# An encoder layer's first token tile: shifted before the weight pieces are split, and multiplied piece by piece

## The chip, the cores and the metric

The kernel runs on one core of a Trainium2 chip. The metric is the device time of one execution in microseconds (us). Before the change it was 2879.99 us, the median of three runs (2879.08 to 2881.88).

## The reference

The reference computes one encoder layer for two requests, one of 512 tokens and one of 1024 tokens, 1024 features each. What matters here is its beginning:

```
mod = silu(c) @ w_ada + b_ada                      # shift, scale and gate, one row per request
h = rmsnorm(x, norm1_w) * (1.0 + sc1) + sh1
proj = h @ w_in                                    # 1024 x 1696
cq, ckv, kr, z, xbc, dt_raw = split(proj)          # 416 latents, 512 z, 768 xbc, 16 dt
```

After it come latent attention and a bidirectional state-space scan on these columns, an output projection, a second modulated norm, and an expert layer in which each of 16 experts takes its top tokens (it fills the last two thirds of the time). Nothing after `h @ w_in` of the first two token tiles is touched by the change.

## The kernel before

The program is a row of stages; the first is `inputs`. It works on 12 tiles of 128 tokens in 6 pairs. TensorE multiplies float32 data as a sum of products of rounded parts: each operand is split into a high part (ScalarE copies it into a rounded type) and a low part (VectorE subtracts the high part from the full value), and each product is high x high, high x low and low x high. For a token tile the split is `high(t)` and `low(t)`, for the weight `w_in` it is `weight(i)` on both engines, in seven pieces: pieces 0 to 6 are rows 0-255 of the latent and z columns, rows 256-511 of them, the 16 dt columns of all rows, rows 512-767, rows 768-1023, and two halves of the 768 xbc columns. Semaphores `w_high` and `w_low` count finished pieces, so each engine's order of pieces is fixed by hand, as is all other work: every engine has its own written-out list.

For a tile, `stats(t)` on ScalarE makes the reciprocal root mean square (Square with accumulation, Ln, Exp; L761 to L768), `normalise(t)` on VectorE applies it (L964), `turn(t, half)` on TensorE transposes it (L1260), `shift(t)` applies scale and shift of the modulation (four of the eight 128-column blocks on ScalarE, L777, four on VectorE, L975) into the buffer `full`, `high(t)` (L789) and `low(t)` (L983) split it, and then TensorE makes the token-major products `nat(t)` (latents and dt, 432 columns into one bank) and `zed(t)` (z, 512 columns into another), each 8 blocks of 3 matmuls (L1270). `take_nat(t)` (L804, L805) and `take_z(t)` (a Silu, L811) on ScalarE empty the banks. After tiles 0 and 1 TensorE does `channels(0)`: the xbc columns of the pair in six groups `xbc(0, c)`, with `turn(2, 0)`, `turn(2, 1)`, `turn(3, 0)` and `turn(3, 1)` behind the first four.

The buffer `full` lies on the same memory as weight piece 0, so before the change the shift of tile 0 waits until piece 0 has been split (`w_low` 1) on both engines. ScalarE's list is: stats of tiles 0 and 1, pieces 0 and 1, shift 0, piece 2, high 0, piece 3, shift 1, piece 4, high 1, piece 5, take_nat(0), piece 6, stats 2 and 3, take_z(0), take_nat(1), take_z(1), then shift and high of tiles 2 and 3. In `take_nat(1)` ScalarE waits until the latents of tile 0 have been stored (`nat_out`). The store is on SP's queue (`store_nat`, L672), behind `store_carry(0)` (L702, L705), which waits for a cleared buffer (`carry_zero`); VectorE clears it (L1179) after it has split piece 6. Tables for Exp and Ln are loaded by hand, with `act.preload_act_table_set("natural_log_exp_and_others")`, at L753, at L898 and later; the table for Silu is loaded by the compiler where a Silu needs it.

Of the kernel before, what the change touches and what calls it, by code (L numbers as in the profile page):

```python
# [22 lines left out]
ACT = mybir.ActivationFunctionType  # L23
AX_X = mybir.AxisListType.X
F32 = mybir.dt.float32
# [3 lines left out]
P = 128  # L29
D = 1024  # L30
KD = D // P
T_OF = (512, 1024)
NT = sum(T_OF) // P
# [11 lines left out]
DIN = DT0 + 2 * NS  # L45
# [231 lines left out]
F_SOFT, F_W, F_NAT, F_Z, F_DOUT = 8984, 9176, 9216, 9632, 10144  # L277
F_SB, F_BTZ, F_CARRY, F_STEPS, F_DTR, F_APOS = 10240, 12032, 12544, 13056, 13312, 13376
F_KJUNK, F_KT4, F_KSS = F_XC, F_XC + 1024, F_XC + 768
F_SLAB, F_RAW_NZ, F_RAW_X = 2048, (10240, 2048, 3904), (6144, 10240)  # L280
FRONT = 13392


E_FULL, E_XB0 = 0, 1024
# [261 lines left out]
def inputs(core, A):  # L546
# [2 lines left out]
    hT, w_hi, w_lo = core.h_parts, *core.w_in  # L549
    x = [A.at(F_X + D * j, D) for j in range(2)]  # L550
    E = core.early
    full, junk = E.at(E_FULL, KD, P), E.at(E_FULL, D)
    xb = [E.at(E_XB0, KC, 260), A.at(F_XB1, KC, 260)]
    xc = [A.at(F_X if p == NPAIR - 1 else F_XC, KC, 256) for p in range(NPAIR)]
    xct = [A.at(F_XCT + KC * P * j, KC, P) for j in range(2)]
# [15 lines left out]
    raw_x = [A.at(at, 4, CONV) for at in F_RAW_X]  # L571
    raw_dt = E.at(E_RAW_DT, KD, 16)
    pieces = [(slice(2 * i, 2 * i + 2), raw_nz[i], ((0, 0, Z0), (L_Z, Z0, X0))) for i in range(4)]
    pieces.insert(2, (slice(0, KD), raw_dt, ((L_DT, 0, 16),)))
    pieces += [(slice(4 * i, 4 * i + 4), raw_x[i], ((L_X, 0, CONV),)) for i in range(2)]
    rows = [E.at(E_MODT + P * b, P) for b in range(2)]
    ss, lnv, rstd = (core.small(f"in_{n}", [P, 2]) for n in ("ss", "ln", "rstd"))
# [50 lines left out]
    def late_half(t):  # L628

        return b_T if t > 1 else b_S3  # L630
# [4 lines left out]
    with nc.Block() as block:  # L635
        @block.sync
        def _(sp):
# [8 lines left out]
            def load_nz(i, piece):  # L646
                sp.dma_start(raw_nz[i], w_in[:, 2 * i:2 * i + 2, 0:X0]).then_inc(piece_in[piece], 16)
# [4 lines left out]
            load_slab(SLABS - 1)  # L652
            load_tile(sp, x[1], x_of, 1, 0, x_in[1])
            load_nz(0, 0)
            sp.dma_start(raw_dt, w_in[:, :, DT0:DIN]).then_inc(piece_in[2], 16)
            load_nz(1, 1)
            sp.wait_ge(rows_mm, 1)
            load_nz(2, 3)
            load_nz(3, 4)
            sp.wait_ge(rows_mm, 2)  # L660
            sp.dma_start(raw_x[0], w_in[:, 0:4, X0:DT0]).then_inc(piece_in[5], 16)
            sp.wait_ge(w_low, 2)
            sp.dma_start(raw_x[1], w_in[:, 4:8, X0:DT0]).then_inc(piece_in[6], 16)

            def load_x(t):
# [83 lines left out]
        def _(act):  # L749
# [6 lines left out]
            def stats(t):  # L756
                if has(t):
                    j = t % 2
                    act.wait_ge(x_in[j], 16 * (t // 2) + 16)
                    act.wait_ge(low_done, t // 2 * 2)  # L760
                    nc.scalar.activation(w_lo[:, 0, 0:D] if t < 2 else junk, x[j], ACT.Square, accum_out=ss[:, j:j + 1]).then_inc(x_order, 1)  # L761
                    act.wait_ge(x_order, 2 * t + 1)
                    nc.scalar.activation(lnv[:, j:j + 1], ss[:, j:j + 1], ACT.Ln, bias=core.eps[:, 0:1],
                                         scale=1.0 / D).then_inc(x_order, 1)
                    act.wait_ge(x_order, 2 * t + 2)
                    if t > 1:
                        act.wait_ge(xn_ready, t - 1)
                    nc.scalar.activation(rstd[:, j:j + 1], lnv[:, j:j + 1], ACT.Exp, scale=-0.5).then_inc(rstd_done, 1)  # L768

            def shift(t):  # L770
                if has(t):
                    r = request(t)
                    act.wait_ge(mod_ready, 1)
                    act.wait_ge(turned, 2 * t + 1)
                    act.wait_ge(low_done, t)
                    for k in range(4):
                        ins = nc.scalar.activation(full[:, k, :], b_T[:, k * P:(k + 1) * P], ACT.Identity,  # L777
                                                   bias=core.mod[:, k, r:r + 1], scale=core.scale1[:, k, r:r + 1])
                    ins.then_inc(sh_act, 1)

            def high(t):
                if has(t):
                    p = t // 2
                    act.wait_ge(sh_act, t + 1)
                    act.wait_ge(sh_dve, t + 1)
                    if p > 1:
                        act.wait_ge(z_mm, 2 * p - 2)
                        act.wait_ge(xbc_mm, 3 * p - 3)
                    nc.scalar.activation(hT[p % 2][:, :, 0, t % 2 * P:t % 2 * P + P], full, ACT.Copy).then_inc(high_done, 1)  # L789

            def weight(i):
                ks, src, parts = pieces[i]
                act.wait_ge(piece_in[i], 16)
                for at, lo, hi in parts:
                    ins = nc.scalar.activation(w_hi[:, ks, at:at + hi - lo], src[:, :, lo:hi], ACT.Copy)
                ins.then_inc(w_high, 1)

            def take_nat(t):
                act.wait_ge(nat_mm, t + 1)
                if t:  # L800
                    act.wait_ge(nat_out, 16 * t)
                if t > 3:
                    act.wait_ge(soft_v, t // 2 - 1)
                nc.scalar.activation(nat_s, b_N[:, 0:NAT], ACT.Copy)  # L804
                nc.scalar.activation(dtr[t // 2 % 2][:, t % 2, :], b_N[:, L_DT:L_DT + 16], ACT.Copy).then_inc(nat_free, 1)  # L805

            def take_z(t):
                act.wait_ge(z_mm, t + 1)
                if t:
                    act.wait_ge(z_out, 16 * t)  # L810
                nc.scalar.activation(z_s, b_Z, ACT.Silu).then_inc(z_free, 1)  # L811
# [63 lines left out]
            stats(0)  # L875
            stats(1)
            weight(0)
            weight(1)
            act.wait_ge(w_low, 1)
            shift(0)  # L880
            weight(2)
            high(0)
            weight(3)
            shift(1)
            weight(4)
            high(1)
            weight(5)
            take_nat(0)
            weight(6)
            stats(2)  # L890
            stats(3)
            take_z(0)
            take_nat(1)
            take_z(1)
            for t in (2, 3):
                shift(t)
# [56 lines left out]
        def _(dve):  # L953
# [12 lines left out]
            def shift(t):  # L966
                if has(t):
                    r = request(t)
                    dve.wait_ge(turned, 2 * t + 2)
                    if t == 0:  # L970
                        dve.wait_ge(w_low, 1)
                    elif t == 1:
                        dve.wait_ge(low_done, 1)
                    for k in range(4, KD):
                        ins = nc.vector.tensor_scalar(full[:, k, :], late_half(t)[:, (k - 4) * P:(k - 3) * P],  # L975
                                                      core.scale1[:, k, r:r + 1], core.mod[:, k, r:r + 1], ALU.mult, ALU.add)
                    ins.then_inc(sh_dve, 1)

            def low(t):
                if has(t):  # L980
                    dve.wait_ge(high_done, t + 1)
                    high = hT[t // 2 % 2][:, :, 0, t % 2 * P:t % 2 * P + P]
                    nc.vector.tensor_tensor(hT[t // 2 % 2][:, :, 1, t % 2 * P:t % 2 * P + P], full, high.bitcast(F32),  # L983
                                            ALU.subtract).then_inc(low_done, 1)

            def weight(i):
# [173 lines left out]
            order.link(mod_columns(nc, core, core.ps[5 + (SLABS - 1) % 2], SLABS - 1))  # L1160
            modulated_gain(nc, core, order, "norm1", core.scale1, KD)
            dve.sem_inc(mod_ready, 1)
            normalise(1)
            weight(0)
            shift(0)
            weight(1)
            weight(2)
            low(0)
            weight(3)
            shift(1)  # L1170
            weight(4)
# [72 lines left out]
        def _(pe):  # L1244
# [16 lines left out]
                                                 core.ident)  # L1261
                    mm.then_inc(turned, 1)

            def terms(out, pairs, first=False):

                for k in range(KD):
                    if first:
                        pe.wait_ge(w_low, (3, 3, 4, 5)[k // 2])
                    for n, (a, b) in enumerate(pairs(k)):
                        mm = nc.tensor.matmul(out, a, b, start=(k == 0 and n == 0), stop=(k == KD - 1 and n == 2))  # L1270
                return mm
# [18 lines left out]
            def by_token(t, out, cols):  # L1290
                high, low = (hT[t // 2 % 2][:, :, part, t % 2 * P:t % 2 * P + P] for part in range(2))
                return terms(out, lambda k: ((high[:, k, :], w_hi[:, k, cols]), (high[:, k, :], w_lo[:, k, cols]),
                                             (low[:, k, :], w_hi[:, k, cols])), t == 0)

            def nat(t):
                if t < 2:
                    pe.wait_ge(high_done, t + 1)
                    pe.wait_ge(low_done, t + 1)
                if t:
                    pe.wait_ge(nat_free, t)  # L1300
                by_token(t, b_N[:, 0:L_Z], slice(0, L_Z)).then_inc(nat_mm, 1)

            def zed(t):
                if t:
                    pe.wait_ge(z_free, t)
                by_token(t, b_Z, slice(L_Z, L_X)).then_inc(z_mm, 1)

            def decays(q):
# [63 lines left out]
            rows_to_columns(SLABS - 1)  # L1372
            for half in range(2):
                turn(1, half)
            for t in range(2):
                nat(t)
                zed(t)
            channels(0)
            for p in range(1, NPAIR):
                a = 2 * p  # L1380
# [1958 lines left out]
```

## Time and profile before

| what | value |
|---|---|
| runs, median (lowest, highest) | 2879.99 us (2879.08, 2881.88) |
| profiled execution, own time | 2879.51 us |
| its span | 2877.7 us |
| TensorE busy | 2750.4 us, 96% |
| VectorE, ScalarE, GpSimd busy | 75%, 53%, 8% |
| mean granted TensorE clock | 0.984 |

The span is the time from the first to the last instruction of the profiled execution. Busy time counts an engine's own work, not its waits. [...] Each engine runs its own list in order, so in a timeline a gap in one engine's rows is a wait, and the name in brackets is what ended it. In the rows PE is TensorE, DVE is VectorE, ACT is ScalarE and SPq is the queue that issues the transfers.

### The profile page before, as it was taken

Reading aid. Unit: us, or ns where it says so; the run is one execution under the profiler, and the core shown is the slowest. Engines: PE = TensorE matmul, PEld = TensorE weight load, DVE = VectorE, ACT = ScalarE, POOL = GpSimd, SP = SyncE. Lnnn points to the kernel's source line nnn. Section 1 sums busy time; section 2 is a strip of 40 time slices with the busy share of each in tenths; the row PEclk is TensorE's granted clock in tenths of the full one; section 3 lists DMA queues with packets and bytes.
Section 4 is the critical chain, followed back from the end, with each engine's and each line's share of the span. In section 5 each row is a group of like instructions: output and inputs, shape, how many; then the busy total and the mean of one; then the engine's idle time right before and its main releaser. Section 6 shows DMA issues by size and latency. Waiting matters only on the chain.

```text
span 2877.7 us, 50423 instructions
## 1 busy us (share of the span) xinstructions
PE 2750.4 (96%) x17762; PEld 2394.0 (83%) x17762; DVE 2154.4 (75%) x4120; ACT 1520.2 (53%) x2869; POOL 237.4 (8%) x222
## 2 busy tenths in 40 slices
PE   6999888999989959999999999999999999999997
PEld 5989555666668849999999999999999999999995
DVE  3565887767765687887878878878878878778786
ACT  4443546454453345555555555555555556555554
POOL 0000421211200000000000000000000000000001
PEclk8999999999999979999999999999999999999999
DMA  7121312122145346867767767767768677677674
GB/s 270 66 69 57 127 38 76 53 106 99 57 148 212 147 170 233 253 219 257 235 228 245 249 217 254 253 214 260 233 230 266 215 246 248 224 246 252 215 234 176
DMA packets 359353, 546.65 MB, mean 190 GB/s; under 512 B 14608, under 2 KB 287760, under 8 KB 359248
## 3 DMA queue, kind: packets, MB, share of 16 engines
q1 hardware_dynamic: 352304, 520.88, 52.9%
q0 software_dynamic: 6944, 24.38, 4.0%
q8 instruction: 65, 1.06, 0.1%
q14 instruction: 40, 0.33, 0.0%
HBM read 493.51 MB, written 51.71 MB: 189 GB/s over the span
## 4 chain that ended last, share of the span: by engine, by line
PE 56%; DVE 4%; issue 2%; ACT 1%; DVEq 0%; ACTq 0%
PE banks L3208 24%; PE banks L3221 16%; PE banks L3209 11%; PE banks L3181 4%; DVE weights_low L2974 1%; PE banks L3148 1%; DVE h_or_keys_or_sums L3065 1%; DVE weighted L3020 1%; DVE hidden L3075 0%; ACT h_or_keys_or_sums L2922 0%; DVE hidden_parts L3077 0%; DVE hidden_parts L3080 0%; DVE keys_or_w_out L3114 0%; DVE slab_down L3121 0%; DVE weighted L3023 0%
## 5 line engine op out<-in xcount | busy, mean ns | idle before, releaser
L3208 PE MATMUL banks<-rowsT_parts,weights_high 128*128 128x384 f32 x4096 | 1214.0, 359 | 12.3 <-DVE hidden_parts L3080 7.8
L3209 PE MATMUL banks<-rowsT_parts,weights_low 128*128 128x192 f32 x4096 | 1026.8, 251 | 0.0
L3209 PEld LDWEIGHTS banks<-rowsT_parts,weights_low 128*128 128x128 f32 x4096 | 781.9, 191 | 22.2
L3208 PEld LDWEIGHTS banks<-rowsT_parts,weights_high 128*128 128x128 f32 x4096 | 770.5, 188 | 22.5 <-DVE hidden_parts L3080 10.5
L2974 DVE TENSOR_TENSOR weights_low<-keys_or_w_out,weights_high 128x1024 fp32r<-128x1024 f32 x512 | 603.7, 1219 | 1.4 <-ACT weights_high L2896 1.4
L2896 ACT ACTIVATE weights_high<-keys_or_w_out 128x1024 fp32r<-128x1024 f32 x512 | 523.6, 1049 | 22.0 <-PEq L2356 22.0
L3065 DVE TENSOR_TENSOR h_or_keys_or_sums<-banks,h_or_keys_or_sums 128x192 f32<-128x192 f32 x512 | 181.7, 355 | 317.3 <-ACT h_or_keys_or_sums L2922 317.3
L2922 ACT ACTIVATE h_or_keys_or_sums<-banks 128x192 f32<-128x192 f32 x512 | 164.9, 322 | 452.8 <-PE banks L3181 333.6
L3221 PE MATMUL banks<-weights_high,hidden_parts 128*128 128x512 f32 x1536 | 403.9, 391 | 0.0
L3221 PEld LDWEIGHTS banks<-weights_high,hidden_parts 128*128 128x128 f32 x1536 | 283.5, 188 | 56.2
L2974 DVE TENSOR_TENSOR weights_low<-slab_down,weights_high 128x1024 fp32r<-128x1024 f32 x256 | 311.6, 1217 | 0.0
L2896 ACT ACTIVATE weights_high<-slab_down 128x1024 fp32r<-128x1024 f32 x256 | 262.3, 1049 | 0.0
L2930 ACT ACTIVATE silu_gate<-h_or_keys_or_sums 128x192 f32<-128x192 f32 x256 | 92.4, 361 | 230.8 <-DVE h_or_keys_or_sums L3065 230.8
L3181 PE MATMUL banks<-weights_low,hidden_parts 128*64 128x512 f32 x512 | 200.6, 393 | 0.0
L2869 POOL DMA_INDIRECT residual<-weighted,rows_out x30 | 47.0, 1568 | 1572.3 <-DVE weighted L3023 1572.3
L2073 PE MATMUL banks<-keys_or_w_out,attention 96*128 96x512 f32 x320 | 162.2, 614 | 7.6 <-DVE arena_attend L1999 4.3
L3221 PE MATMUL banks<-weights_low,hidden_parts 128*128 128x512 f32 x512 | 157.7, 389 | 0.0
L1810 ACT ACTIVATE arena_attend<-banks 128x512 f32<-128x512 f32 (+1 forms) x96 | 50.4, 525 | 168.9 <-PE banks L2086 168.7
L2626 PE MATMUL banks<-w_out_high,mixed_parts 128*128 128x512 f32 x384 | 127.2, 399 | 0.2 <-DVE w_out_low L2514 0.2
L1864 DVE TENSOR_REDUCE mix_top<-banks 128x1 f32<-128x1024 f32 (+1 forms) x96 | 100.2, 1043 | 27.0 <-PE banks L2073 26.9
L2086 PEld LDWEIGHTS banks<-masks,arena_attend 128*128 128x128 f32 x640 | 74.6, 141 | 53.0 <-issue 29.6
L1270 PE MATMUL banks<-w_in_high,h_parts 128*128 128x512 f32 (+1 forms) x384 | 117.6, 383 | 0.9 <-DVE h_parts L983 0.9
(377 smaller groups left out, 3660.5 us busy)
## 6 DMA issues: line engine op xcount, KB each, us to landing
keys_or_w_out<-w_gate SPq DMA_DIRECT2D x128, 1024.0 KB, 5.6
keys_or_w_out<-w_up SPq DMA_DIRECT2D x128, 1024.0 KB, 7.1
slab_down<-w_down SPq DMA_DIRECT2D x128, 1024.0 KB, 4.8
arena_attend<-w_ada SPq DMA_DIRECT2D x8, 2048.0 KB, 7.6
attention<-ssd_tiles SPq DMA_DIRECT2D x12, 992.0 KB, 8.9
ssd_tiles<-arena_inputs SPq DMA_DIRECT2D x24, 256.0 KB, 2.0
mixed<-attention SPq DMA_DIRECT2D x12, 512.0 KB, 2.9
residual<-arena_output SPq DMA_DIRECT2D x12, 512.0 KB, 2.6
```

Of the source, the lines that this page charges most:

```text
L1270: mm = nc.tensor.matmul(out, a, b, start=(k == 0 and n == 0), stop=(k == KD - 1 and n == 2))
L1864: nc.vector.tensor_reduce(top[:, h % 2:h % 2 + 1], core.banks[:, h % 2 * 1024:h % 2 * 1024 + keys_n], AX_X, ALU.max).then_inc(topped, 1)
L2073: mm = nc.tensor.matmul(core.banks[:, h % 2 * 1024 + k0:h % 2 * 1024 + k0 + 512], qT[j][0:DQK, h, :], kT[0:DQK, h, k0:k0 + 512], start=Tru ...
L2626: mm = nc.tensor.matmul(core.ps[6 * j + half], a, b[:, k, cols], start=(k + n == 0), stop=(k == 7 and n == 2))
L2896: nc.scalar.activation(like(n, w_hi), unit_of(raw, n), ACT.Copy).then_inc(unit_hi, 1)
L2922: nc.scalar.activation(sums[:, kind, fc % 2], core.ps[2 * (fc % 2) + kind][:, CT:2 * CT], ACT.Copy).then_inc(low_out, 1)
L2974: nc.vector.tensor_tensor(like(n, w_lo), unit_of(raw, n), like(n, w_hi[:].bitcast(F32)), ALU.subtract).then_inc(unit_lo, 1)
L3065: nc.vector.tensor_tensor(sums[:, kind, fc % 2], core.ps[2 * (fc % 2) + kind][:, 0:CT], sums[:, kind, fc % 2], ALU.add).then_inc(sum_done, 1)
L3181: return nc.tensor.matmul(y_banks[1][0:CAP[0], cols], h_parts[:, fc, prompt_hi], w_lo[:, UNITS.index((2, fc)), cols], start=False, stop=en ...
L3208: nc.tensor.matmul(out[:, 0:2 * CT], w_hi[:, u, block], x[:, k, :], start=k == 0, stop=False)
L3209: mm = nc.tensor.matmul(out[:, 0:CT], w_lo[:, u, block], x[:, k, 0:CT], start=False, stop=k == KD - 1)
L3221: mm = nc.tensor.matmul(y_banks[b][:, cols], h_parts[:, fc, tokens], w[:, u, cols], start=step == 0 and first, stop=step == STEPS - 1 and ...
```

## The change

The shift of tile 0 no longer shares memory with piece 0: it has a buffer of its own at F_FULL. Both shifts of tile 0 come directly after the modulation on VectorE and after piece 0 on ScalarE. The dt columns become piece 1 instead of piece 2. TensorE multiplies the first tile in `first_tile`: per block of rows it makes the three products of the 432 columns and then the three of the 512 columns, and it waits for the weight pieces one after the other. On ScalarE `take_z(0)` and `take_nat(1)` change places with their neighbours. `nat` and `zed` lose the special cases for tile 0.

```diff
+F_FULL = 12096
-    full, junk = E.at(E_FULL, KD, P), E.at(E_FULL, D)
+    full, junk = [A.at(F_FULL, KD, P), *(E.at(E_FULL, KD, P) for _ in range(NT - 1))], E.at(E_FULL, D)
-    pieces.insert(2, (slice(0, KD), raw_dt, ((L_DT, 0, 16),)))
+    pieces.insert(1, (slice(0, KD), raw_dt, ((L_DT, 0, 16),)))
...
-            sp.dma_start(raw_dt, w_in[:, :, DT0:DIN]).then_inc(piece_in[2], 16)
-            load_nz(1, 1)
+            sp.dma_start(raw_dt, w_in[:, :, DT0:DIN]).then_inc(piece_in[1], 16)
+            load_nz(1, 2)
...
-            sp.wait_ge(w_low, 2)
+            sp.wait_ge(w_low, 3)
             sp.dma_start(raw_x[1], w_in[:, 4:8, X0:DT0]).then_inc(piece_in[6], 16)
...
@@ ScalarE
             weight(0)
+            shift(0)
             weight(1)
+            high(0)
+            weight(2)
+            weight(3)
             act.wait_ge(w_low, 1)
-            shift(0)
-            weight(2)
-            high(0)
-            weight(3)
             shift(1)
             weight(4)
             high(1)
             weight(5)
             take_nat(0)
+            take_z(0)
             weight(6)
+            take_nat(1)
             stats(2)
             stats(3)
-            take_z(0)
-            take_nat(1)
             take_z(1)
@@ VectorE, shift(t)
-                    if t == 0:
-                        dve.wait_ge(w_low, 1)
-                    elif t == 1:
+                    if t == 1:
                         dve.wait_ge(low_done, 1)
@@ VectorE
             dve.sem_inc(mod_ready, 1)
+            shift(0)
             normalise(1)
             weight(0)
-            shift(0)
             weight(1)
+            low(0)
             weight(2)
-            low(0)
             weight(3)
             shift(1)
             weight(4)
@@ TensorE
-                    if first:
-                        pe.wait_ge(w_low, (3, 3, 4, 5)[k // 2])
...
+            def first_tile():
+                pe.wait_ge(high_done, 1)
+                pe.wait_ge(low_done, 1)
+                for k in range(KD):
+                    if k % 2 == 0:
+                        pe.wait_ge(w_low, k // 2 + 2)
+                    high, low = (hT[0][:, k, part, 0:P] for part in range(2))
+                    for bank, done, cols in ((b_N[:, 0:L_Z], nat_mm, slice(0, L_Z)), (b_Z, z_mm, slice(L_Z, L_X))):
+                        for n, (a, b) in enumerate(((high, w_hi), (high, w_lo), (low, w_hi))):
+                            mm = nc.tensor.matmul(bank, a, b[:, k, cols], start=k + n == 0, stop=k == KD - 1 and n == 2)
+                        if k == KD - 1:
+                            mm.then_inc(done, 1)
...
-            for t in range(2):
-                nat(t)
-                zed(t)
+            first_tile()
+            nat(1)
+            zed(1)
             channels(0)
```

## Rows read from the trace of the kernel before

**Rows 1.** The page, busy time, share of the span and instructions of each engine
```profile
PE 2750.4 (96%) x17762; PEld 2394.0 (83%) x17762; DVE 2154.4 (75%) x4120; ACT 1520.2 (53%) x2869; POOL 237.4 (8%) x222
```

**Rows 2.** TensorE by stretch: stretch, length, busy us, granted clock, DMA share, GB/s
```profile
32.00:36.00 4.00, 0.17 (x1) 0.71 1.03 412
47.00:47.50 0.50, 0.50 (x3) 0.66 1.05 426
50.00:60.00 10.00, 10.00 (x49) 1.00 0.19 68
```

**Rows 3.** Timeline 32 to 42 us: start, duration, engine, line, out<-in, count [idle before, releaser]
```profile
32.49 1.84 ACT L795 ACTIVATE w_in_high<-h_or_keys_or_sums 128x832 fp32r<-128x832 f32 x2 [0.77 <-DMA h_or_keys_or_sums<-w_in]
32.61 0.17 DVE L264 TENSOR_TENSOR scale<-scale,cols 128x16 f32<-128x16 f32 x1
32.95 0.75 DVE L964 TENSOR_SCALAR arena_inputs<-arena_inputs,in_rstd 128x1024 f32<-128x1024 f32 x1 [0.16 <-DVE scale L264]
34.37 2.16 DVE L990 TENSOR_TENSOR w_in_low<-h_or_keys_or_sums,w_in_high 128x832 fp32r<-128x832 f32 x2 [0.67 <-ACT w_in_high L795]
35.31 1.84 ACT L795 ACTIVATE w_in_high<-arena_inputs 128x832 fp32r<-128x832 f32 x2 [0.98 <-DMA arena_inputs<-w_in]
36.64 1.37 DVE L975 TENSOR_SCALAR h_or_keys_or_sums<-banks,scale,mod 128x128 f32<-128x128 f32 x4
37.06 1.49 ACT L777 ACTIVATE h_or_keys_or_sums<-banks,mod,scale 128x128 f32<-128x128 f32 x4
...
38.43 0.32 ACT L795 ACTIVATE w_in_high<-h_or_keys_or_sums 128x128 fp32r<-128x128 f32 x1
38.63 1.06 ACT L789 ACTIVATE h_parts<-h_or_keys_or_sums 128x1024 fp32r<-128x1024 f32 x1
...
38.69 1.94 PE L1260 MATMUL banks<-masks,arena_inputs 128*128 128x128 f32 x8 [6.53 <-ACT h_or_keys_or_sums L777]
...
40.19 1.23 DVE L983 TENSOR_TENSOR h_parts<-h_or_keys_or_sums,h_parts 128x1024 fp32r<-128x1024 f32 x1
...
41.51 0.70 PE L1270 MATMUL banks<-w_in_high,h_parts 128*128 128x432 f32 x1 [0.88 <-DVE h_parts L983]
```

**Rows 4.** Timeline of TensorE: two matmuls of nat(0), the second of nat(1), the first of channels(0)
```profile
42.01 0.56 PE L1270 MATMUL banks<-w_in_low,h_parts 128*128 128x432 f32 x1
...
43.09 0.56 PE L1270 MATMUL banks<-w_in_low,h_parts 128*128 128x432 f32 x1
...
54.70 0.36 PE L1270 MATMUL banks<-w_in_low,h_parts 128*128 128x432 f32 x1
...
64.75 0.40 PE L1270 MATMUL banks<-h_parts,w_in_high 128*128 128x256 f32 x2
```

**Rows 5.** Timeline 49 to 61 us, ScalarE and the store of the latents on SP
```profile
49.14 0.52 ACT L804 ACTIVATE arena_inputs<-banks 128x416 f32<-128x416 f32 x1 [0.44 <-PE banks L1270]
...
49.62 2.79 ACT L795 ACTIVATE w_in_high<-arena_inputs 128x3072 fp32r<-128x3072 f32 x1
...
52.28 1.07 ACT L761 ACTIVATE h_or_keys_or_sums<-arena_inputs 128x1024 f32<-128x1024 f32 x1
...
55.62 1.28 ACT L811 ACT_TABLE_LOAD   x1
...
56.92 0.60 ACT L811 ACTIVATE arena_inputs<-banks 128x512 f32<-128x512 f32 x1
...
58.01 0.45 SPq L672 DMA_DIRECT2D latents<-arena_inputs  x1
...
60.13 0.52 ACT L804 ACTIVATE arena_inputs<-banks 128x416 f32<-128x416 f32 x1 [2.61 <-DMA latents<-arena_inputs]
```

**Rows 6.** Waits of the SP queue, 0 to 110 us: us in total, times, longest us
```profile
SPq L702 <- DVE arena_inputs L1179: 15.6, 1, 15.6
```

**Rows 7.** Timeline of TensorE: turn(2, 0) and turn(2, 1)
```profile
67.57 0.60 PE L1260 MATMUL banks<-masks,arena_inputs 128*128 128x128 f32 x4
...
70.85 0.60 PE L1260 MATMUL banks<-masks,arena_inputs 128*128 128x128 f32 x4
```

More of the change, by code:

```diff
@@ L776, in shift @@
                     for k in range(4):
-                        ins = nc.scalar.activation(full[:, k, :], b_T[:, k * P:(k + 1) * P], ACT.Identity,
+                        ins = nc.scalar.activation(full[t][:, k, :], b_T[:, k * P:(k + 1) * P], ACT.Identity,
                                                    bias=core.mod[:, k, r:r + 1], scale=core.scale1[:, k, r:r + 1])
@@ L788, in high @@
                         act.wait_ge(xbc_mm, 3 * p - 3)
-                    nc.scalar.activation(hT[p % 2][:, :, 0, t % 2 * P:t % 2 * P + P], full, ACT.Copy).then_inc(high_done, 1)
+                    nc.scalar.activation(hT[p % 2][:, :, 0, t % 2 * P:t % 2 * P + P], full[t], ACT.Copy).then_inc(high_done, 1)
             def weight(i):
@@ L969, in shift @@
                     dve.wait_ge(turned, 2 * t + 2)
-                    if t == 0:
-                        dve.wait_ge(w_low, 1)
-                    elif t == 1:
+                    if t == 1:
                         dve.wait_ge(low_done, 1)
                     for k in range(4, KD):
-                        ins = nc.vector.tensor_scalar(full[:, k, :], late_half(t)[:, (k - 4) * P:(k - 3) * P],
+                        ins = nc.vector.tensor_scalar(full[t][:, k, :], late_half(t)[:, (k - 4) * P:(k - 3) * P],
                                                       core.scale1[:, k, r:r + 1], core.mod[:, k, r:r + 1], ALU.mult, ALU.add)
@@ L982, in low @@
                     high = hT[t // 2 % 2][:, :, 0, t % 2 * P:t % 2 * P + P]
-                    nc.vector.tensor_tensor(hT[t // 2 % 2][:, :, 1, t % 2 * P:t % 2 * P + P], full, high.bitcast(F32),
+                    nc.vector.tensor_tensor(hT[t // 2 % 2][:, :, 1, t % 2 * P:t % 2 * P + P], full[t], high.bitcast(F32),
                                             ALU.subtract).then_inc(low_done, 1)
@@ L1262, in turn, with terms @@
                     mm.then_inc(turned, 1)
-            def terms(out, pairs, first=False):
+            def terms(out, pairs):
                 for k in range(KD):
-                    if first:
-                        pe.wait_ge(w_low, (3, 3, 4, 5)[k // 2])
                     for n, (a, b) in enumerate(pairs(k)):
@@ L1292, in by_token @@
                 return terms(out, lambda k: ((high[:, k, :], w_hi[:, k, cols]), (high[:, k, :], w_lo[:, k, cols]),
-                                             (low[:, k, :], w_hi[:, k, cols])), t == 0)
-            def nat(t):
[L1296 to L1300, printed above, removed]
+                                             (low[:, k, :], w_hi[:, k, cols])))
+            def first_tile():
[10 more added lines that the diff above has]
+                            mm.then_inc(done, 1)
+            def nat(t):
+                if t == 1:
+                    pe.wait_ge(high_done, 2)
+                    pe.wait_ge(low_done, 2)
+                pe.wait_ge(nat_free, t)
                 by_token(t, b_N[:, 0:L_Z], slice(0, L_Z)).then_inc(nat_mm, 1)
             def zed(t):
-                if t:
-                    pe.wait_ge(z_free, t)
+                pe.wait_ge(z_free, t)
                 by_token(t, b_Z, slice(L_Z, L_X)).then_inc(z_mm, 1)
```

## The prediction

> **What bounds the kernel now.** I read the page first: TensorE is busy 96% of the span [rows 1], so a change elsewhere counts only where it moves TensorE. The edit lies in the first 80 us, so I then read TensorE by stretch. From 50 us on it is full at the full clock [rows 2]; before 41.5 us it mostly waits. The matmuls of tile 0 start at 41.51, ended by VectorE's `low(0)` [rows 3]. From there every microsecond by which TensorE gets earlier or later stays in the total, because nothing idles behind it. Third, I read ScalarE and SP from 49 to 61 us [rows 5, 6], because the diff reorders ScalarE there.
>
> **Part 1, the start of tile 0 (removes a wait).** The modulation is ready at 32.61 + 0.17 = 32.78, and VectorE's next instruction starts at 32.95 [rows 3]. The durations of [rows 3] in the new order give, on VectorE: shift 0 1.37 (to 34.3), normalise(1) 0.75 (35.0), piece 0 2.16 (37.2), the dt piece 0.3 (taken like ScalarE's 0.32). On ScalarE: piece 0 ends at 34.33, shift 0 1.49 (35.7), dt 0.32 (36.0), high 0 1.06 (36.9). Consecutive instructions overlap by about 0.1 us. So `low(0)` starts behind the dt piece at 37.2 to 37.3 and ends at 38.4, against 41.42 before: the first matmul starts at 38.5, **3.0 us earlier**. The transposes of tile 1 (1.94 us [rows 3]) can start at 35.8 and end at 37.7, beside this.
>
> **Part 2, the first tile on TensorE.** Tile 1's 48 matmuls, the same work at the full clock, go from 54.5 (one matmul before the row at 54.70) to 64.75, 10.25 us or 1.28 per block of rows [rows 4]. At the half clock three matmuls of 432 columns take 43.09 - 42.01 = 1.08, and three of 512 in proportion 1.28, so 2.36 per block. The clock is at half from about 33.7 us and rose at 47.35, that is 5.8 us after uninterrupted work began at 41.5 [rows 2, 3]. With the same 5.8 us it would rise at 44.3: 2.5 blocks by then, 5.5 blocks at 1.28 behind it, end at 51.3. The pieces are ahead: piece 2 (rows 256-511; its data landed by 35.31 [rows 3]) has its low part at 40.9, piece 3 at 43.0, piece 4, behind shift 1, at 46.4, and the pairs of blocks need them at about 43.2, 46.3 and 48.8. Tile 0 ends at 51.3 against 54.5 before. Then `nat(1)` waits for `take_nat(0)`, which used to be long over: the latents' last matmul now lies only 0.7 us ahead of the tile's end, the copies take about 0.6 [rows 5], so 0.2 us is lost. **TensorE is 3.0 us early at tile 1**, and stays so to the end of `xbc(0, 0)`: 64.6 instead of 67.57 [rows 7].
>
> **Part 3, what the new ScalarE order delays (moves work).** `take_z(0)` now stands ahead of piece 6, and `take_nat(1)` ahead of the stats of tile 2. Before, piece 6 began at 49.62. Now ScalarE waits for z of tile 0 (51.3 plus about 0.2), loads the Silu table (1.30 from start to start) and runs the Silu (0.60) [rows 5]: piece 6 starts at 53.3, **3.7 us later**. Its matmuls come at 61.8 and are not touched. But VectorE's piece 6 and its clearing of the carry buffer follow, SP waits for the latter [rows 6], and only behind the carry stores does it issue the store of the latents at 58.01; `take_nat(1)` waited for that store until 60.13 [rows 5]. From piece 6's end on ScalarE (52.41) to 60.13 is 7.7 us, all of it fixed, so `take_nat(1)` starts at 56.1 + 7.7 = 63.8. Before, the stats of tiles 2 and 3 had been made during this wait; now they are queued behind it, and `normalise(2)`, `turn(2, 0)` and `shift(2)` wait for them.
>
> The stats of both tiles took 55.62 - 52.28 = 3.34 us [rows 5] with no table load inside, because the Silu came after them. Now a Silu stands on either side. No row shows an Ln behind a Silu without a load by hand, so the number of added loads is bounded: at least 2 (one set with Ln and Exp, and Silu's back), at most 5 (one for each Ln, each Exp, and Silu's). I take 5: the set with both functions is named by hand at every place where the kernel needs it, and no such line stands here, so I assume that the compiler, which places a load for one function at a time, takes a set for that function alone. One load is 1.30 us [rows 5]. At 5: stats 2 from 64.4, its root at 64.4 + 1.7 + 2.6 = 68.7, normalised at 69.5; stats 3 done at 64.4 + 3.34 + 5.2 = 72.9; Silu's load 1.30, Silu 0.60, `shift(2)` 1.49: 76.3. `turn(2, 0)` starts at 69.5 and `turn(2, 1)` at 76.3 against 70.85 [rows 7]: **5.4 us late**.
>
> Between them lies `xbc(0, 1)`, 70.85 - 67.57 - 0.60 = 2.7 us [rows 7]. TensorE stands still from 64.6 to 69.5; at 32 us the clock had fallen during a shorter pause [rows 2], so this group runs at half clock, about 5.2 us, ending at 75.6 at the latest: under the wait that ends at 76.3. Behind `turn(2, 1)` tiles 2 and 3 follow their old chain and the 5.4 us stay.
>
> [...]
>
> **Part 4, edits at nothing.** dt as piece 1: the same instructions. Waiting for `w_low` 3 delays the load of piece 6's data by 0.8 us (40.10 to 40.9); that data is needed at 53.3 instead of 49.6. If it were late, it would add one for one. The extra buffer has no instruction.
>
> **The sum.** -3.0 (start, clock, tile 0, take_nat wait), then +8.4 at `turn(2, 0)` and `turn(2, 1)`: **+5.4 us**. The profiled execution took 2879.51, close to the median 2879.99; I put it on the median: **2885.4 us**. About 0.2% (5.8 us) is what a measurement of this kernel can tell from no change, so my forecast is slower in mechanism but just inside that bound.
>
> **Rivals.**
> 1. Two added loads. [...] In numbers of rows: root of tile 2 at 67.4, `turn(2, 0)` 68.2, `shift(2)` ends at 76.3 - 3.9 = 72.4. `xbc(0, 1)` at half clock from 69.2 may then outlast it, by up to 2 us. +1.5 to +3.4, say +2.0: 2882.0. For it: nothing in the code forbids it. Against it: the lines by hand.
> 2. The gain is kept (the other side, not slower). If ScalarE passes `take_nat(1)` in time, with its stats done before TensorE's 64.6, the start's 3.0 us remain: 2877.0. It decides by the store: it must land before about 59 instead of 63.8. Against it: [rows 6], the carry stores stand ahead, and the 2.61 us wait at 60.13 [rows 5] is the same wait already.
> 3. Clock. If the clock comes back with the first stretch of transposes and matmuls, at 40.5, tile 0 ends 1.6 us earlier, and with it the whole chain: +3.8, 2883.8. If TensorE is instead still or again at half clock after 76.3, since it stood still for a microsecond ahead of it, 5.8 us of such work lose up to 2.7: +8.1, 2888.1. For it: [rows 2]; against it: the uninterrupted `xbc(0, 1)` of over 5 us, as long as what brought the clock back at 47.35.
>
> **How the numbers follow.** Forecast with five loads, +4.5 to +6.5: 0.48. Two (or three) loads: 0.17. Clock early with five loads: 0.12. Clock still low behind the wait: 0.13. Gain kept: 0.06. The rest, 0.04, anything larger. Within 0.2% lie rival 1, the early clock, the kept gain, and two thirds of the forecast: 0.66. Slower by over 0.2%: a third of the forecast, the low clock and some of the rest, 0.31. Faster by over 0.2% would need 5.8 us where the start yields 3.0: 0.03. The range from 2880.5 to 2888.2 leaves out the kept gain and the far ends.
>
> **What would show it.** The first L1270 row at 38.5; tile 0's end near 51.3; piece 6's L795 (3072 wide) at 53.3; L804 of tile 1 released by the latents' store at 63.8; table loads between L761 and L768; TensorE's L1260 idle twice, some 5 us ahead of 69.5 and up to 3 ahead of 76.3, released by L964 and L777. No idle TensorE between 50 and 80 us would make the prediction wrong in its main step.

## The result and the profile after

The changed kernel took 2886.1 us (median of 16 runs, 2883.46 to 2888.12), the kernel before, measured beside it, 2880.28 us (16 runs, 2879.04 to 2882.82). The ratio is 1.0019 with a 95% interval from 1.0012 to 1.0026: some 5.5 us slower. The profiled execution took 2884.45 us, its span is 2882.7 us.

The first view is the timeline of the changed kernel from 32 to 51 us, where the first tile is made (start, duration, engine, line, out<-in, count, and the idle time before it with what ended it). These rows answer [rows 3]. Lines have moved by a few: `shift` on VectorE is L974, `normalise` L965, `low` L982, the split of weights L989, `first_tile` L1301.

```profile
32.78 1.37 DVE L974 TENSOR_SCALAR arena_inputs<-banks,scale,mod 128x128 f32<-128x128 f32 x4 [0.16 <-DVE scale L264]
...
34.06 0.74 DVE L965 TENSOR_SCALAR arena_inputs<-arena_inputs,in_rstd 128x1024 f32<-128x1024 f32 x1
34.84 2.36 DVE L989 TENSOR_TENSOR w_in_low<-h_or_keys_or_sums,w_in_high 128x832 fp32r<-128x832 f32 x3
37.38 1.23 DVE L982 TENSOR_TENSOR h_parts<-arena_inputs,h_parts 128x1024 fp32r<-128x1024 f32 x1 [0.17 <-ACT h_parts L790]
...
38.71 0.70 PE L1301 MATMUL banks<-w_in_high,h_parts 128*128 128x432 f32 x1 [0.42 <-issue]
39.21 0.56 PE L1301 MATMUL banks<-w_in_low,h_parts 128*128 128x432 f32 x1
...
50.41 0.43 PE L1267 MATMUL banks<-w_in_high,h_parts 128*128 128x432 f32 x1
```

`shift(0)` on VectorE now follows the modulation at once, `low(0)` ends at 38.61, and the first matmul starts at 38.71 instead of 41.51. Tile 1's first matmul (L1267) starts at 50.41 instead of 54.5. So by 50 us TensorE is 4.1 us early, more than the 3.0 of the forecast, because of the clock. This is TensorE by stretch (stretch, length, busy us, granted clock as a share of the full one, DMA share, GB/s):

```profile
40.00:41.00 1.00, 1.00 (x4) 0.50 1.04 421
41.00:42.00 1.00, 1.00 (x6) 0.94 0.75 301
42.00:43.00 1.00, 1.00 (x6) 1.00 0.88 184
...
64.00:65.00 1.00, 0.00 (x0) 1.00 0.56 213
65.00:66.00 1.00, 0.00 (x0) 1.00 0.00 0
66.00:67.00 1.00, 0.00 (x0) 1.00 0.00 0
67.00:68.00 1.00, 0.00 (x0) 1.00 0.00 0
68.00:69.00 1.00, 0.83 (x5) 0.72 0.00 0
69.00:70.00 1.00, 1.00 (x7) 0.50 0.03 8
```

The 0.94 of the slice from 41 us puts the return of the clock at 41.1 us, 2.4 us after the matmuls began; in the profile of [rows 2] it took 5.8 us. The second half of these rows is what loses the gain: four full slices without a matmul, where the kernel before had none. What made TensorE wait stands in the timeline of ScalarE (L812 is the Silu, L796 piece 6, L805 `take_nat(1)`, L764 and L769 Ln and Exp) and of SP from 50 to 75 us, which answers [rows 5]:

```profile
50.28 1.28 ACT L812 ACT_TABLE_LOAD   x1
51.58 0.60 ACT L812 ACTIVATE arena_inputs<-banks 128x512 f32<-128x512 f32 x1
52.07 2.77 ACT L796 ACTIVATE w_in_high<-arena_inputs 128x3072 fp32r<-128x3072 f32 x1
62.57 0.52 ACT L805 ACTIVATE arena_inputs<-banks 128x416 f32<-128x416 f32 x1 [7.73 <-DMA latents<-arena_inputs]
...
64.22 1.28 ACT L764 ACT_TABLE_LOAD   x1
65.51 0.29 ACT L764 ACTIVATE in_ln<-in_ss,eps 128x1 f32<-128x1 f32 x1
65.83 1.28 ACT L769 ACT_TABLE_LOAD   x1
67.12 0.20 ACT L769 ACTIVATE in_rstd<-in_ln 128x1 f32<-128x1 f32 x1
...
68.38 1.28 ACT L764 ACT_TABLE_LOAD   x1
...
69.99 1.28 ACT L769 ACT_TABLE_LOAD   x1
...
71.50 1.28 ACT L812 ACT_TABLE_LOAD   x1
72.80 0.60 ACT L812 ACTIVATE arena_inputs<-banks 128x512 f32<-128x512 f32 x1
73.29 1.50 ACT L778 ACTIVATE h_or_keys_or_sums<-banks,mod,scale 128x128 f32<-128x128 f32 x4
```
```profile
59.58 0.35 SPq L703 DMA_DIRECT2D ssd_tiles<-arena_inputs  x1
59.97 0.43 SPq L706 DMA_DIRECT2D ssd_tiles<-arena_inputs  x1
60.45 0.46 SPq L673 DMA_DIRECT2D latents<-arena_inputs  x1
```

ScalarE stands still for 7.73 us ahead of `take_nat(1)`, released by the store of the latents, which SP issues at 60.45, behind the two stores of the carry (L703, L706). The stats of tiles 2 and 3, which used to fill this time, come behind it, with a table load ahead of every Ln and every Exp and one for the Silu behind them: five loads between `take_nat(1)` and `take_z(1)`, where there was none. In the kernel before, the same two Ln (L763) and two Exp (L768) came after the load by hand at L753 with no Silu between, and no load stands among them up to the Silu's at 55.62 [rows 5]. These are that load and the four, from its timeline of ScalarE:

```profile
6.04 1.28 ACT L753 ACT_TABLE_LOAD   x1
...
53.47 0.29 ACT L763 ACTIVATE in_ln<-in_ss,eps 128x1 f32<-128x1 f32 x1
53.80 0.20 ACT L768 ACTIVATE in_rstd<-in_ln 128x1 f32<-128x1 f32 x1
...
55.08 0.29 ACT L763 ACTIVATE in_ln<-in_ss,eps 128x1 f32<-128x1 f32 x1
55.40 0.20 ACT L768 ACTIVATE in_rstd<-in_ln 128x1 f32<-128x1 f32 x1
```

The two releases that TensorE then waits for, from its timeline (L1259 is `turn`), answer [rows 7]:

```profile
68.17 0.91 PE L1259 MATMUL banks<-masks,arena_inputs 128*128 128x128 f32 x4 [4.44 <-DVE arena_inputs L965]
...
74.85 0.66 PE L1259 MATMUL banks<-masks,arena_inputs 128*128 128x128 f32 x4 [1.64 <-ACT h_or_keys_or_sums L778]
```

`turn(2, 0)` is 0.6 us later than before and `turn(2, 1)` 4.0 us. From the first tile to there TensorE has no other wait that the kernel before had not.

### The profile page after: what moved, and what is told of

The parts are those of the page before. It is cut to its first block, busy times and chain, and to the rows that moved or that the text cites. A ratio compares the mean times of both kernels' runs of the same rounds, so it can differ in the third digit from the quotient of the medians.

```text
span 2882.7 us, 50427 instructions
## 1 busy us (share of the span) xinstructions
PE 2747.8 (95%) x17762; PEld 2392.2 (83%) x17762; DVE 2155.5 (75%) x4120; ACT 1527.2 (53%) x2874; POOL 236.4 (8%) x222
## 4 chain that ended last, share of the span: by engine, by line
PE 56%; DVE 4%; issue 2%; ACT 1%; DVEq 0%; ACTq 0%
PE banks L3216 24%; PE banks L3229 16%; PE banks L3217 11%; PE banks L3189 4%; DVE weights_low L2982 1%; PE banks L3156 1%; DVE h_or_keys_or_sums L3073 1%; DVE weighted L3028 1%; DVE hidden L3083 0%; ACT h_or_keys_or_sums L2930 0%; DVE hidden_parts L3085 0%; DVE hidden_parts L3088 0%; PE banks L2327 0%; DVE keys_or_w_out L3122 0%; DVE slab_down L3129 0%
## 5 line engine op out<-in xcount | busy, mean ns | idle before, releaser
L2007 DVE COPY arena_attend<-banks 128x512 f32<-128x512 f32 (+1 forms) x96 | 57.5, 599 | 79.1 <-PE banks L2094 79.1
```

## Experiments

All times are medians of a kernel's runs beside runs of the kernel before on the same chip; a ratio is to that kernel before. "Profile" is one execution of each.

**The changed kernel again (e0_after, e10_after_third).**

> The changed kernel itself once more, beside the others. My theory: the start gains 3 us (more where the clock comes back early, as in the first profile: tile 0 ended at 50.2 us instead of 51.3), and turn(2, 1) then waits for the chain take_z(0), piece 6, carry buffer, store of the latents, take_nat(1), stats with 5 added table loads. turn(2, 1) at 74.5 to 76.5 us (before: 70.85), time 1.0012 to 1.0026 of the kernel before. Rival (noise or placement of later stages): turn(2, 1) late by less than 3 us and the rest of the difference behind 340 us.

Measured: 2885.8 against 2880.63 us, ratio 1.0021 [1.0012, 1.0030]. `turn(2, 1)` at 74.97.

> The changed kernel for a third profile. Question: where the 1.5 us lie by which the median difference to before (5.5 to 5.8 us) exceeds the lateness of turn(2, 1) in the first two profiles (4.0 and 4.1). Theory: the clock came back early in those two (41.1 and 41.5 us); where it comes back at 43 to 45 us, tile 0 ends up to 1.8 us later and turn(2, 1) starts at 75.5 to 76.5. Rival: it is behind turn(2, 1), with 2807.9 us or more from there to the end again.

Measured: clock back at 42.1 us, `turn(2, 1)` at 74.85 again, 2883.0 us of span. It started its matmuls earlier (37.97), so the later clock cost nothing in the end. The rival finds its 2807.9 us or more (2808.2 us behind `turn(2, 1)`). The theory is not settled: the clock did not come back at 43 us or later in this profile. Profiles of the variants below with the same first tile bear on it. With the clock back at 41.1, 43.8 and 44.6 us (the changed kernel, e1_joint_table, e3_again) the Silu of `take_z(0)` starts at 51.58, 52.55 and 53.32. From there to `take_nat(1)` it is 11.0 us in all three profiles of the changed kernel and in that of e1_joint_table. So a clock that is back at 44.6 would put the changed kernel's `turn(2, 1)` some 1.7 us later, which is an estimate from these rows; no profile of the changed kernel shows it.

**One table for both functions (e1_joint_table).**

```diff
             weight(6)
+            act.preload_act_table_set("natural_log_exp_and_others")
             take_nat(1)
             stats(2)
```

> Changed kernel plus one table load by hand of the set that holds both Ln and Exp, placed behind piece 6, where ScalarE waits 7.7 us for the store of the latents anyway. My theory (the loads between the stats are on the path): L762 to L769 without loads, only Silu's load left on the path, 4 loads of 1.30 gone: shift(2) ends 5.2 us earlier, turn(2, 1) at 69.7 us if the clock holds during the remaining stall of 2 us ahead of turn(2, 0), to 71 if it falls. Time 1.0 us faster to 1 us slower than the kernel before, so 4 to 5 us faster than the changed kernel. Rival (loads are hidden, the store alone sets the end): less than 1.5 us faster than the changed kernel.

Measured: 2880.35 against 2880.63 us, ratio 1.0001 [0.9992, 1.0010], 5.4 us faster than the changed kernel measured beside it. Its ScalarE timeline:

```profile
53.04 2.77 ACT L796 ACTIVATE w_in_high<-arena_inputs 128x3072 fp32r<-128x3072 f32 x1
55.83 1.28 ACT L892 ACT_TABLE_LOAD   x1
63.52 0.52 ACT L805 ACTIVATE arena_inputs<-banks 128x416 f32<-128x416 f32 x1 [6.41 <-DMA latents<-arena_inputs]
...
65.18 0.30 ACT L764 ACTIVATE in_ln<-in_ss,eps 128x1 f32<-128x1 f32 x1
65.51 0.20 ACT L769 ACTIVATE in_rstd<-in_ln 128x1 f32<-128x1 f32 x1
...
67.48 1.28 ACT L812 ACT_TABLE_LOAD   x1 [0.16 <-issue]
```

One load, inside the wait, takes the place of four on the path. The store is still waited for (6.41 us), so TensorE still stands before `turn(2, 0)` (66.56), after which the clock falls (67.7) and `xbc(0, 1)` outlasts ScalarE: `turn(2, 1)` at 71.43. In this profile that is 3.4 us earlier than in the changed kernel's, less than the median shows, because the clock was back only at 43.8 and `take_nat(1)` starts 0.95 us later (63.52 against 62.57). From `take_nat(1)` to the start of `shift(2)` on ScalarE it is 5.75 us (69.27) instead of 10.72 (73.29). The four loads were on the path; the rival of hidden loads falls.

**The store ahead of the carry (e2_store_first).**

```diff
-            store_carry(0)
-            for t in range(2):
-                store_nat(t)
-                store_z(t)
+            store_nat(0)
+            store_z(0)
+            store_carry(0)
+            store_nat(1)
+            store_z(1)
```

> Changed kernel, but SP issues the stores of tile 0's latents and z ahead of the carry stores (which wait for VectorE's piece 6). My theory (take_nat(1) waits for the queue order on SP and for nothing else): L805 of tile 1 starts at about 55.5 us, right after its matmuls, instead of 62.57; the five loads remain, so turn(2, 0) is no longer late, and turn(2, 1) is at about 68 us. Time 2.5 to 3.5 us faster than the kernel before, 7 us faster than the changed one. Rival (the five loads alone make the loss): at most 3 us faster than the changed kernel, still not faster than before.

Measured: 2879.11 against 2880.63 us, ratio 0.9996 [0.9987, 1.0005]; 6.7 us faster than the changed kernel. Its timelines of ScalarE and TensorE:

```profile
54.19 0.52 ACT L806 ACTIVATE arena_inputs<-banks 128x416 f32<-128x416 f32 x1 [0.54 <-PE banks L1268]
...
62.37 0.60 PE L1260 MATMUL banks<-masks,arena_inputs 128*128 128x128 f32 x4
66.47 0.66 PE L1260 MATMUL banks<-masks,arena_inputs 128*128 128x128 f32 x4 [0.67 <-ACT h_or_keys_or_sums L779]
```

`take_nat(1)` follows its matmuls, and of the two waits of TensorE only the last 0.67 us of the second are left. The wait for the store was the order on SP and nothing else, and the rival, that the five loads alone make the loss, falls. Either repair alone brings the kernel back to the time before. The two overlap: taking four loads off the path is worth 5.4 us while the wait for the store stands (e1), and 2.2 us once it is gone (e3_both against this run). The median is 1 us short of what was expected; the profile, whose clock came back at 39.2 us, the earliest of all that fell in the first tile, is 2.5 us shorter than before's.

**Both repairs (e3_both, e3_again).**

> Changed kernel with both edits: the joint table by hand behind piece 6, and tile 0's stores ahead of the carry stores. My theory: no wait of TensorE but some 0.2 us from 38.7 us to turn(2, 1), which starts at 66.9 us where tile 0 ends at 50.2: 3.5 to 4.5 us faster than the kernel before (ratio 0.9985). Rival (a fixed part of the loss lies elsewhere, for instance in interleaving two banks): less than 2.5 us faster than before.

> The kernel with both repairs once more, as the measure for the two kernels built on it: 2876 to 2878, ratio 0.998 to 0.9995. In its profile turn(2, 1) at 66 to 68 us, depending on when the clock comes back (39 to 44 us in the four profiles so far of this first tile).

Measured: 2876.96 against 2880.63 us, ratio 0.9990 [0.9981, 0.9999], and the second time 2877.19 against 2880.24 us, 0.9988 [0.9979, 0.9997]. In the profiles `turn(2, 1)` starts at 67.61 and 68.54, the clock being back at 43.6 and 44.6, with no wait on TensorE ahead of it. This is the version to keep: 3 to 4 us faster than before and some 8 to 9 faster than the changed kernel.

**ScalarE's old order (e4_old_scalar_order).**

```diff
             take_nat(0)
-            take_z(0)
             weight(6)
-            take_nat(1)
             stats(2)
             stats(3)
+            take_z(0)
+            take_nat(1)
             take_z(1)
```

> Changed kernel with ScalarE's old order behind piece 5: take_nat(0), piece 6, stats 2, stats 3, take_z(0), take_nat(1), take_z(1); SP as in the changed kernel. My theory: no table loads between the stats and no wait for the store ahead of them, but zed(1) now waits for take_z(0): piece 6 to 53.1 us, stats to 56.4, Silu's load and Silu to 58.3, so TensorE idles some 3 us ahead of zed(1) (55.2) and nothing behind; turn(2, 1) at about 70 us, 1 us ahead of the kernel before. Time 2879 to 2880.5, ratio 0.9995 to 1.0000. Rival (the ScalarE order is innocent, the loss is in the first tile): as slow as the changed kernel, 1.0015 to 1.0025.

Measured: 2881.36 against 2880.24 us, ratio 1.0006 [0.9997, 1.0015]. The waits of TensorE, 30 to 110 us (line, releaser: us in total, times, longest):

```profile
PE banks L1259 <- DVE arena_inputs L965: 2.9, 1, 2.9
PE banks L1267 <- ACT arena_inputs L812: 2.7, 1, 2.7
```

The first is `turn(1)` as before; the second is the forecast wait of `zed(1)` for `take_z(0)`. The stats carry no loads, and `turn(2, 0)` doesn't wait. So the loss of the changed kernel is in ScalarE's new order (4 us of 5 are gone with it), but the old order turns the gain into another wait. The time was expected 1 to 2 us lower. In this profile the modulation was ready 1.0 us later than in that of e0_after (first matmul at 39.72 against 38.71) and the clock back only at 45.7; whether that holds for the other ten executions, whose median is as high, was not seen.

**Bank by bank (e5_bank_by_bank).** Both repairs, with the loops of `first_tile` exchanged.

```diff
-                for k in range(KD):
-                    ...
-                    for bank, done, cols in (...):
+                for bank, done, cols in (...):
+                    for k in range(KD):
+                        if k % 2 == 0 and done is nat_mm:
+                            pe.wait_ge(w_low, k // 2 + 2)
```

> The kernel with both repairs (joint table by hand, stores first), but the first tile bank by bank: all eight blocks of the 432 columns, each pair behind its piece, and then the 512 columns. It takes away the piece-by-piece part alone. My theory: the 432 columns then wait for piece 4's low part (46.5 us) and end at 47.7 to 48.5, the 512 columns add 5.55: tile 0 ends at 53.5 to 54 instead of 49 to 51, so 2.5 to 4 us slower than with both repairs, 2880 +- 1. Rival (the early shift alone brings the gain, interleaving nothing): within 1 us of the kernel with both repairs.

Measured: 2880.8 against 2880.24 us, ratio 1.0002 [0.9993, 1.0011], 3.6 us behind e3_again. Its TensorE timeline:

```profile
44.49 0.35 PE L1303 MATMUL banks<-w_in_high,h_parts 128*128 128x432 f32 x1
46.23 0.46 PE L1303 MATMUL banks<-w_in_high,h_parts 128*128 128x432 f32 x1 [1.39 <-DVE w_in_low L991]
...
53.06 0.36 PE L1269 MATMUL banks<-w_in_high,h_parts 128*128 128x432 f32 x1
```

The 432 columns run out of pieces at 44.8 us and wait 1.4 for piece 4, and tile 1 starts at 53.06, just ahead of the range expected. `turn(2, 1)` is at 69.38 in this profile, 0.8 to 1.8 us behind the two with both repairs; the medians are 3.6 and 3.8 us behind. Both say that the piece-by-piece order brings a part of the gain, by the medians nearly all of it; its size between 0.8 and 3.8 us is not settled by these runs.

**TensorE kept busy (e6_kept_busy, e7_kept_busier).** Added transposes of a mask, results unused, ahead of `turn(1)` (22, then 36) and, in the second, 10 behind it.

```diff
+            for _ in range(22):
+                nc.tensor.transpose(b_N[:, 0:P], core.masks[:, M_LE, :], core.ident)
             for half in range(2):
                 turn(1, half)
```

> The kernel with both repairs, and 22 transposes of a mask into an unused bank on TensorE between the last column of the modulation and the transposes of tile 1, where TensorE stands idle from 32 to 35.5 us; their results are thrown away. My theory (the clock falls for want of work there and costs 1 to 2.5 us of the first tile): granted clock 1.0 from 35 us on, tile 0 paced by the pieces (40.9, 43.0, 46.5) and done by 49.2 in every execution, 1 to 2 us faster than the kernel with both repairs, about 2875.5 to 2876. Rival (the clock falls all the same, or the added work delays turn(1)): no gain, or up to 1 us slower.

Measured: 2876.52 against 2880.24 us, ratio 0.9984 [0.9975, 0.9993], 0.7 us below e3_again, within the interval. The transposes ran at the full clock and were over at 33.5; TensorE then paused for 2.2 us ahead of `turn(1)` and for 1.3 ahead of the first tile, the clock fell at 37.3, in the second pause, and was back at 44.1.

> Both repairs, and more of the added transposes: 36 ahead of the transposes of tile 1 and 10 behind them, since with 22 the clock still fell at 37.3 us, after TensorE had stood idle from 33.5 to 35.7. My theory: TensorE is at work from 31 to 38 us almost without a gap, the granted clock stays 1.0 through the first tile, which is then paced by the pieces and ends at 49 us or a little after; 1 to 2 us faster than the kernel with both repairs (about 2875.5). Rival: the clock falls all the same before 44 us, or the added work, at half clock, pushes the first matmul behind 38.5: no gain or a loss of up to 2 us.

Measured: 2878.02 against 2879.97 us, ratio 0.9992 [0.9983, 1.0001]. In the profiled execution the clock does what was expected:

```profile
31.20 4.09 PE L1384 MATMUL banks<-masks 128*128 128x128 f32 x36
35.90 1.06 PE L1261 MATMUL banks<-masks,arena_inputs 128*128 128x128 f32 x8 [0.60 <-ACT arena_inputs L779]
36.80 1.25 PE L1388 MATMUL banks<-masks 128*128 128x128 f32 x10
38.26 0.44 PE L1303 MATMUL banks<-w_in_high,h_parts 128*128 128x432 f32 x1 [0.21 <-issue]
...
65.63 0.60 PE L1261 MATMUL banks<-masks,arena_inputs 128*128 128x128 f32 x4
```
TensorE in that stretch (stretch, length, busy us, granted clock, DMA share, GB/s):
```profile
30.00:66.00 36.00, 34.95 (x233) 1.00 0.64 239
```

The granted clock is 1.0 from 30 to 66 us and the span 2871.3 us, the shortest of all. But of the 11 timed runs only two (2873.1 and 2873.7) are of that kind; the other nine lie between 2877.6 and 2879.3. The median shows no gain over both repairs, so the expectation missed. The two have a mean granted clock of 0.989 and 0.988, the nine 0.984 to 0.986, so the nine were granted less of the clock. That this was in the first tile is likely but not shown, since only one execution was profiled.

**The kernel before again (e8_before_again, e9_before_third).**

> The kernel before once more, for a second profile. Question: how much of the difference between profiled spans is laid down by turn(2, 1). My theory: turn(2, 1) starts at 70 to 72 us, and from there to the end of the span it is 2806.5 to 2809 us, as in all profiles of the changed kernel and its variants (2806.6 to 2808.9). Rival (the change also costs something behind turn(2, 1)): 2806 or less again, as in the first profile of before (2806.85).

> The kernel before a third time, for a third profile: as for the second. turn(2, 1) at 70 to 72 us, 2806.5 to 2809 us from there to the end.

Measured: `turn(2, 1)` at 70.56 and 71.18, spans 2878.4 and 2878.1: 2807.8 and 2806.9 us behind it. With the first profiles there are three of either kernel. `turn(2, 1)` is late by 4.0 us in the mean, and from there to the end the changed kernel takes 2807.9, 2808.4 and 2808.2 us, the kernel before 2806.9, 2807.8 and 2806.9. The mean difference of 0.9 us appears between the attention and the output projection: the projection's first weight load starts at 853.2, 852.2 and 851.2 us before and at 858.0, 858.4 and 856.4 after. From 834 to 862 us the mean granted clock is 0.88 in the three profiles of before and in the third of the changed kernel, and 0.82 in its first two, the late ones: the clock was at half from about 840 to 843 us there, while TensorE worked. Single variants spread over more than 0.9 us (2805.7 to 2808.9), so whether it belongs to the change is open.

## Why the prediction came out right, and where it did not

The forecast was 2885.4 us, +5.4; measured +5.5 (by the ratio) to +5.8 (by the medians). The sum was right in its mechanism and its signs. That the total agrees to half a microsecond is in part luck: in the profiles two misses cancel, a clock that came back earlier than the sum has it and some 1.5 us that the sum has no term for.

- **Part 1, the start.** Forecast: first matmul at 38.5, 3.0 us early. Measured 38.71, 38.71 and 37.97 in three profiles. Right, though the start of both kernels moves by itself: the modulation is ready at 32.8, 33.7 and 32.8 us in the profiles of before and at 32.6, 33.0 and 31.7 in those of the changed kernel.
- **Part 2, the first tile.** Forecast: end at 51.3, clock back at 44.3. Measured: tile 1 starts at 50.41, clock back at 41.1 (41.5 and 42.1 in the others). The term for the clock was mis-sized by some 1.2 us for these profiles: I took the 5.8 us that the one trace of before showed as the delay, and it was 2.4, 2.8 and 4.1 us here. Rival 3's early clock, given 12%, is near what they show. The mistake lies in taking one execution's delay as the kernel's: the kernel before shows 2.9 and 4.9 us in its other two profiles, and the variants with the same first tile 1.1 us once and 5.6 to 6.1 us five times. The pieces were never late and the wait for `take_nat(0)` was about 0.2 us, as worked out.
- **Part 3, ScalarE's order.** Every step was found in its place: piece 6 after `take_z(0)` at 52.07 (forecast 53.3), `take_nat(1)` released by the store at 62.57 (63.8), five loads, `turn(2, 0)` at 68.17 (69.5), `turn(2, 1)` at 74.85 (76.3). `xbc(0, 1)` ran at half clock only from 68.4 to 71.9 us and ended at 73.2 (75.6 at the latest in the sum), under the wait either way. The pause at 32 us from which its half clock was argued was not the shorter one: it lasted 6.53 us [rows 3] against 4.44 here, and the clock fell at 33.7 us, 1.5 us into it. The four times forecast are all 1.2 to 1.5 us early, mostly by the clock's term, and from tile 1's first matmul to `turn(2, 1)` it is 24.4 us (74.85 - 50.41) where the sum has 24.8 (76.3 - 51.5). The choice of five loads was an assumption on the compiler; the trace bears it out, with one at each Ln and each Exp (64.22, 65.83, 68.38, 69.99) and one at the Silu (71.50), 1.28 us each and 1.29 to 1.30 from start to start of the next instruction. The least number named, two, is what e1 shows with the set for both functions loaded by hand: that load at 55.83, none at the two Ln and two Exp between 65.18 and 67.31, and the Silu's at 67.48. The four fewer on the path were worth 5 us. Rival 1 (2882.0) is out for this kernel.
- **Part 4, edits at nothing.** The data of piece 6 was there in time: its row at 52.07 follows the Silu with no wait.
- **The total.** By the profiles the step at `turn(2, 1)` is +4.0, not +5.4. Of the other 1.5 us of the medians, 0.9 show behind `turn(2, 1)` in the profiles, at a place that the change doesn't touch, where two of the three were at half clock for longer. I had no term for this. The rest may have to do with which executions were profiled: in both series of the changed kernel the profiled one was quicker than the median (2884.45 against 2886.1 us, 2885.21 against 2885.8). A later return of the clock in most executions, by the estimate under e10_after_third, would account for it, and the sum with its return at 44.3 would then fit them better than it fits the profiles; that is argued and not shown.

## What to carry to other kernels

When a wait is removed, list what the engine did during the old wait and where that work goes now: here the stats of two tiles had been free, and the new order queued them behind a store. A queue's order is a dependency too; the store waited for two unrelated ones ahead of it, and exchanging them was worth more (6.7 us) than the whole early start (3 to 4 us). Where a Silu stands between groups of Ln and Exp, look for a table load at every one of them in the timeline; here there were five of 1.28 us each, and loading the joint table by hand behind the Silu, at a moment when ScalarE waited anyway, took four of the five off the path.

## What the runs showed of the hardware

The granted clock's timing changes from execution to execution of one program. With matmuls starting between 38.0 and 39.7 us, it was back at 1.0 at 39.2, 41.1, 41.5, 42.1, 43.6, 43.8, 44.1, 44.6 and 45.7 us in the nine profiles whose interleaved first tile began at half clock, that is 1.1 to 6.1 us after its first matmul. The same standstill of 4.4 us (63.7 to 68.2) of the changed kernel was followed by the fall of the clock at 66.0 us in one profile, and at 68.4 and 68.8 us, when it was already over, in the other two. With pauses of 0.60 and 0.21 us between the added transposes, `turn(1)` and the first tile it did not fall in the one profile of e7_kept_busier; with pauses of 2.2 and 1.3 us it fell in that of e6_kept_busy. A sum that has a term for the clock's return should carry several microseconds of spread for it.
